# A hybrid decoder layer on 8 cores: own tiles taken as every fourth of the sequence, and two work streams woven into one program per engine

**Profiler page.** How to read it: one execution, slowest core, us unless ns; L and a number is a source line. 1 busy time by engine, 2 the same in 40 slices (tenths; PEclk the granted TensorE clock), 3 DMA queues, 4 the chain that set the end, 5 groups by cost and what they waited for, 6 DMA issues and landing times.

```text
span 1346.8 us, 22593 instructions; the slowest of 8 cores (1341.0 to 1346.8 us)
## 1 busy us (share of the span) xinstructions
PE 1203.5 (89%) x8657; PEld 836.1 (62%) x8657; DVE 751.8 (56%) x999; ACT 735.8 (55%) x1051; POOL 50.1 (4%) x82
## 2 busy tenths in 40 slices
PE   3778899999999977887889997979999999999996
PEld 1223344444444433556767876868888888888885
DVE  2789798999899688587546565213131313313131
ACT  3666577777778647668566766314233242423332
POOL 1001000000000000000001010100000000000000
PEclk9789899999999989988989999989999999999998
DMA  8365565324540422146758887960010101001000
GB/s 259 116 111 133 104 111 108 79 47 112 108 94 1 71 49 54 32 110 126 156 107 142 145 148 138 159 120 34 30 64 1 64 1 64 32 33 64 1 32 32
DMA packets 18571, 114.30 MB, mean 85 GB/s; under 512 B 2337, under 2 KB 2721, under 8 KB 11682
## 3 DMA queue, kind: packets, MB, share of 16 engines
q0 software_dynamic: 10976, 62.66, 28.4%
q1 hardware_dynamic: 7490, 50.20, 11.3%
HBM read 133.56 MB, written 33.55 MB: 124 GB/s over the span
## 4 chain that ended last, share of the span: by engine, by line
PE 62%; ACT 15%; DVE 10%; issue 8%; DMA 4%; ACTq 0%; DVEq 0%; SPq 0%; POOLq 0%
ACT mem L961 13%; PE pmem L935 12%; PE pmem L917 10%; PE pmem L920 10%; PE pmem L555 8%; PE pmem L549 5%; PE pmem L668 4%; DMA mem<-w_down 3%; DVE mem L1357 3%; DVE mem L1365 3%; PE pmem L578 2%; PE pmem L576 2%; ACT L961 2%; PE pmem L829 2%; PE pmem L626 2%
## 5 line engine op out<-in xcount | busy, mean ns | idle before, releaser
L961 ACT ACTIVATE mem<-pmem 128x512 f32<-128x512 f32 (+7 forms) x322 | 250.6, 800 | 434.2 <-PE pmem L920 194.2
L1365 DVE SCALAR_TENSOR_TENSOR mem<-mem 128x512 f32<-128x512 f32 (+4 forms) x472 | 315.8, 737 | 151.9 <-ACT mem L961 145.4
L961 ACT ACTIVATE mem<-mem 128x512 f32<-128x512 f32 (+7 forms) x342 | 291.2, 891 | 35.3 <-DMA mem<-xs 10.2
L1357 DVE TENSOR_TENSOR mem<-mem,pmem 128x512 bf16<-128x512 f32 (+1 forms) x96 | 69.6, 731 | 252.9 <-ACT mem L961 242.3
L1357 DVE TENSOR_TENSOR mem<-mem 128x1024 f32<-128x1024 f32 (+5 forms) x94 | 151.3, 1624 | 87.2 <-ACT mem L961 84.7
L917 PE MATMUL pmem<-mem 128*128 128x256 bf16 x1408 | 182.5, 273 | 0.0
L920 PE MATMUL pmem<-mem 128*128 128x256 bf16 x1408 | 182.5, 273 | 0.0
L555 PE MATMUL pmem<-mem 128*128 128x512 bf16 x640 | 158.2, 404 | 14.0 <-DVE mem L1357 14.0
L935 PE MATMUL pmem<-mem 128*128 128x256 bf16 x1408 | 158.9, 275 | 6.8 <-DMA mem<-w_down 6.8
L935 PEld LDWEIGHTS pmem<-mem 128*128 128x128 bf16 x1408 | 138.9, 99 | 24.4 <-issue 7.1
L961 ACT ACT_TABLE_LOAD x83 | 106.5, 1283 | 82.8 <-PE pmem L578 42.3
(11 more groups left out here) (83 smaller groups left out, 828.3 us busy)
## 6 DMA issues: line engine op xcount, KB each, us to landing
h1d<-mem POOLq DMA_DIRECT2D x16, 1024.0 KB, 9.3
mem<-h1d SPq DMA_DIRECT2D x16, 1024.0 KB, 4.9
mem<-xs POOLq DMA_DIRECT2D x13, 1024.0 KB, 10.0
outp<-mem SPq DMA_DIRECT2D x16, 512.0 KB, 2.8
mem<-xs SPq DMA_DIRECT2D x6, 1024.0 KB, 21.0
mem<-w_uvg SPq DMA_DIRECT2D x3, 2048.0 KB, 12.6
mem<-w_gate POOLq DMA_DIRECT2D x8, 704.0 KB, 16.5
mem<-w_up POOLq DMA_DIRECT2D x8, 704.0 KB, 17.0
```

The lines of the kernel that those rows point to most:

```text
L961: return e.activation(out=out, in_=in_, func=func, **kw)
L1357: return e.tensor_tensor(out=out, in0=a, in1=b, op=op)
L1365: return e.scalar_tensor_tensor(out=out, in0=a, scalar=s, in1=b, op0=op0, op1=op1)
```

**Old kernel.**

| | value |
|---|---|
| median of 3 runs | 1353.01 us (1349.07 to 1387.24) |
| profiled execution, its own time | 1348.38 us |
| its span, the slowest of 8 cores | 1346.8 us (others from 1341.0) |
| PE busy | 1203.5 us, 89%, 8657 matmuls |
| DVE busy / ACT busy | 751.8 us (56%) / 735.8 us (55%) |
| chain that ended last | PE 62%, ACT 15%, DVE 10%, issue 8%, DMA 4% |
| DMA moved | 114.30 MB, mean 85 GB/s |

**Reference program.**

```python
def rglru_group(xr, gr, ...):                 # 512 wide, runs over the whole sequence
    xc = causal_dwconv(xr, conv_w, conv_b)    # 4 taps
    r = sigmoid(blockdiag(xc) @ w_a + b_a)
    i = sigmoid(blockdiag(xc) @ w_x + b_x)
    log_a = -8.0 * r * softplus(-lam)
    a = exp(log_a); mult = sqrt(-expm1(2.0 * log_a))
    h = associative_scan(a, mult * (i * xc))  # along all 8192 positions
    return gelu(gr) * h

def token_mixer(h, ...):
    zu, zv, xr, gr = split(h @ w_in)          # 1024 -> 4 x 512
    y_g = gmlp_group(zu, zv, ...)             # chunks of 128 positions
    y_r = rglru_group(xr, gr, ...)
    return concat(rms_norm(y_g), rms_norm(y_r)) @ w_out

def reference(x, mem, ...):                   # x (2, 8192, 1024), mem (2, 256, 1024)
    y = token_mixer(rms_norm(h), ...);            h = h + rms_norm(y)
    y = mem_cross_attention(rms_norm(h), rms_norm(mem), w_q, w_kv, w_o)
    h = h + rms_norm(y)                       # 4 heads, 256 memory tokens
    y = swiglu(rms_norm(h), w_gate, w_up, w_down) # 1024 -> 2816 -> 1024
    return h + rms_norm(y)
```

**Modification.** A core j of four now owns tiles j, 4+j, 8+j and 12+j of its sequence. The stream is shifted by 3-j tiles of zeros, so that the own tiles are always tiles 3, 7, 11 and 15 of 16 (`own(t)`). Everything an own tile needs besides the scan (gMLP, gate input, output projection, attention, FFN) is one pass g of 0 to 3, at 512 positions per tile; `h1d` is gone. Each engine's program is two generators, the recurrence (`r`) and the own work (`w`), and a fixed string `ORDER` says how many steps of each follow one another.

The weights no longer stay resident: 28 slabs of 128x4096 bf16 pass through a ring of four buffers, each a full pass once per own tile. In pass 0 a slab is read as f32 from the input with a converting DMA (the first three by plain DMA and scaled on ScalarE), used, and also stored to DRAM as bf16 (`w_bf`); passes 1 to 3 read it from there. The gate bias is now the bias operand of the tanh, the filler matmuls are gone, and FFN matmuls have 512 columns instead of 256. The work tiles `thr` and `thi` are single instead of double, and own work and recurrence have PSUM banks of their own. The recurrence works channel group by channel group (halves and quarters of the 512), where before some steps covered all four at once.

The diff, cut to its core:

```diff
+ORDER = {
+    "PE": (
+        "10r 1w 2r 1w 12r 1w 2r 1w 2r 1w 12r 6w 4r 1w 2r 1w 3r 2w 5r 1w 4r 1w 8r 2w 2r 1w 1r 11w 2r 3w 2r 4w 2r 4w 1r "
...
+def interleave(order, streams):
+    for run in order.split():
+        for _ in range(int(run[:-1])):
+            next(streams[run[-1]], None)
+    for s in streams.values():
+        for _ in s:
+            pass
...
+        ring = [ar.alloc([4096], BF16) for _ in range(4)]
...
         def own(t):
+            return t % 4 == 3
...
+        runits = [("P", 0, c) for c in range(4)]
+        for t in range(NS):
+            if t + 1 < NS:
+                runits += [("P", t + 1, 0), ("P", t + 1, 1)]
+            runits += [("A", t, u) for u in range(8)]
+            if t + 1 < NS:
+                runits += [("P", t + 1, 2), ("P", t + 1, 3)]
+            if t == 3:
+                nr0 = len(runits)
+        rpos = {u: n for n, u in enumerate(runits)}
+
+        def rbank(n):
+            return (4, 5, 0, 1)[n % 4] if n < nr0 else 4 + n % 2
+
...
+        wunits = []
+        for g in range(NG):
+            wunits += [("UV", g, b) for b in range(4)] + [("GI", g, h) for h in range(2)]
+            wunits += [("SP", g, j) for j in range(2)] + [("TR", g, j) for j in range(2)]
+            if g == 0:
+                nw0 = len(wunits)
+            wunits += [("Y", g, i) for i in range(4)]
+            if g == 0:
+                wunits += [("K", 0, u) for u in range(4)]
+            wunits += [("Q", g, 0), ("Q", g, 1), ("Q", g, 2), ("S", g, 0), ("S", g, 1), ("Q", g, 3), ("T", g, 0)]
+            wunits += [("V", g, 0), ("V", g, 1), ("S", g, 2), ("S", g, 3), ("O", g, 0), ("O", g, 1), ("T", g, 1)]
+            wunits += [("V", g, 2), ("V", g, 3), ("O", g, 2), ("O", g, 3)]
+            wunits += [("G", g, f) for f in range(FC)] + [("D", g, u) for u in range(4)]
+        wpos = {u: n for n, u in enumerate(wunits)}
+
...
+        def loaded(n):
+
+            if n < 3:
+                return c_fw, KC * (n + 1)
+            if n < NK + NSL:
+                return wl[n % 4], 16 * sum(1 for m in range(n % 4, n + 1, 4) if m >= 3)
+            return wh[n % 4], 16 * ((n - NK - NSL) // 4 + 1)
...
+                for i in range(NSL):
+                    n = slab_no(0, i)
+                    e.wait_ge(*loaded(n))
+                    b = slab_bytes(n)
+                    e.dma_start(out=wb_d[i][:, b], in_=ring[n % 4][:, b]).then_inc(ww[n % 4], 16)
+                    yield
+                for g in range(1, NG + 1):
...
+                        if g < NG:
+                            n = NK + NSL * g + i
+                            e.wait_ge(w_mm, last_use(n - 4))
+                            e.wait_ge(ww[n % 4], 16 * (NSL // 4))
+                            b = slab_bytes(n)
+                            e.dma_start(out=ring[n % 4][:, b], in_=wb_d[i][:, b]).then_inc(wh[n % 4], 16)
...
+                for n in range(3, NK + NSL):
+                    i = slab_of(n)[1]
+                    if n >= 4:
+                        e.wait_ge(w_mm, last_use(n - 4))
+                        j = slab_of(n - 4)[1]
+                        if j >= 0:
+                            e.wait_ge(ww[n % 4], 16 * (j // 4 + 1))
+                    src = ws_d[n] if n < 24 else wdn_d[n - 24]
+                    e.dma_start(out=ring[n % 4][:, slab_bytes(n)], in_=src).then_inc(wl[n % 4], 16)
+                    yield
...
-            def busy(n):
-
-                e.wait_ge(*held[6])
-                for _ in range(n):
-                    e.matmul(ps[6], lhsT=ones1024, rhs=obig, start=True, stop=True)
-
...
-            def gates(t, h):
-                e.wait_ge(l_xcb, 2 * t + h + 1)
-                for kind, w_, b0 in (("R", wab, 0), ("I", wxb, 512)):
-                    p = unit(kind, t, h)
-                        e.matmul(p[:, j * NT:(j + 1) * NT], lhsT=biasT[0:33, b0 + c * 128:b0 + (c + 1) * 128],
...
+                def gate(t, u):
+                    p = bank("A", t, u)
+                    c = u // 2
+                    if t == 0:
+                        e.wait_ge(c_wab, 32)
+                    e.wait_ge(l_cb, 2 * t + c // 2 + 1)
+                    e.matmul(p, lhsT=(wab, wxb)[u % 2][:, c, :], rhs=xcb[:, c, :], start=True, stop=True).then_inc(l_gt, 1)
...
+                for t in range(NS):
+                    if t + 1 < NS:
+                        project(t + 1, 0)
+                        yield
+                        project(t + 1, 1)
+                        yield
+                    for u in range(8):
+                        gate(t, u)
+                        yield
+                    if t + 2 < NS:
+                        stat(t + 2, 0)
+                        yield
+                    if t + 1 < NS:
+                        project(t + 1, 2)
+                        yield
+                        project(t + 1, 3)
+                        yield
+                    if t + 2 < NS:
+                        stat(t + 2, 1)
+                        yield
+
+            def own_work():
+                done = [0, 0]
+
...
+                def f_gu(g, f):
+                    p = unit("G", g, f)
+                    need(g, 9 + f // 2)
+                    w_ = slab(g, 9 + f // 2)
+                    if f == 0:
+                        e.wait_ge(w_ap, 32 * g + 32)
+                    for w in range(2):
+                        for k in range(KC):
+                            c0 = 2048 * w + k * 256 + (f % 2) * 128
+                            ins = e.matmul(halves(p[:, w * NT:(w + 1) * NT]), lhsT=w_[:, c0:c0 + 128], rhs=chunk(xn, k),
+                                           start=(k == 0), stop=(k == KC - 1))
+                        if w == 0:
+                            yield
+                    ins.then_inc(w_mm, 1)
+                    yield
+
...
+                def f_down(g, u):
+                    p = unit("D", g, u)
+                    for jj in range(2):
+                        need(g, 20 + 2 * u + jj)
+                        w_ = slab(g, 20 + 2 * u + jj)
+                        for k in range(FC):
+                            if u == 0 and jj == 0 and (k == 0 or k >= 18):
...
+                def tanh(t, u):
+                    c = u // 2
+                    if t == 0 and u == 0:
+                        e.wait_ge(c_hb, 1)
+                    if t:
+                        e.wait_ge(l_sc, 4 * (t - 1) + c + 1)
+                    e.wait_ge(l_gt, 8 * t + u + 1)
+                    A((thr, thi)[u % 2][:, c, :], rps("A", t, u), AF.Tanh, scale=0.5,
...
+                def clamp(t, h):
+                    e.wait_ge(l_ea, 4 * t + 2 * h + 2)
+                    if t:
+                        e.wait_ge(l_h, t)
+                    if t and own(t - 1):
+                        e.wait_ge(w_pd, 2 * (t // 4 - 1) + 2)
+                    a = flat(thr[:, 2 * h:2 * h + 2, :])
+                    STT(flat(tm[:, 2 * h:2 * h + 2, :]), a, CL, a, ALU.min, ALU.mult).then_inc(l_cl, 1)
+
```

More of the change, by code:

```diff
@@ L98, in build_program @@
         ps = [pmem[:, 512 * i:512 * (i + 1)] for i in range(8)]
+        pair = [pmem[:, 1024 * r:1024 * (r + 1)] for r in range(2)]
         def sem(name):
@@ L105, in build_program @@
         ones1024 = ar.alloc([128], BF16)
+        ones512 = ar.alloc([128], BF16)
         ones1 = ar.alloc([128], BF16)
         ident = ar.alloc([128], BF16)
[L108 to L131, removed]
+        selc = ar.alloc([132], BF16)
@@ L141, in build_program @@
[L141 to L151, removed]
@@ L177, in build_program @@
[L177 to L185, removed]
@@ new lines, in build_program @@
+        sqw = [ar.alloc([1024], BF16) for _ in range(2)]
+        u_off = ar.off
+        ar.alloc([30720 // 4], F32)
+        krs = rsA[:, 0:256]
+        gu = ar.at(u_off, [4, 512], F32)
+        gv = [ar.at(u_off + 8192 + 2048 * r, [512], F32) for r in range(2)]
+        yb = [ar.at(u_off + 8192 + 2048 * r, [512], BF16) for r in range(2)]
+        vb = [ar.at(u_off + 12288 + 1024 * b, [512], BF16) for b in range(4)]
+        yrn = ar.at(u_off + 12288, [4, NT], BF16)
+        wsr = [ar.at(u_off + 16384 + 1024 * r, [512], BF16) for r in range(2)]
@@ new lines, in build_program @@
+        gg = ar.at(u_off + 18432, [4, NT], F32)
+        xq = ar.at(u_off + 18432, [2 * KC, NM], BF16)
+        yg = ar.at(u_off + 26624, [4, NT], BF16)
+        qT = ar.at(u_off, [2 * KC, NM], BF16)
+        oT = ar.at(u_off + 8192, [KC, NM], BF16)
+        pT = ar.at(u_off + 12288, [KC, NM], BF16)
+        pf = [ar.at(u_off + 16384 + 4096 * b, [D], F32) for b in range(2)]
+        pb = [ar.at(u_off + 24576 + 2048 * b, [D], BF16) for b in range(2)]
+        fact = ar.at(u_off, [FC, NT], BF16)
@@ new lines, in build_program @@
+        fsg = [ar.at(u_off + 22528 + 2048 * r, [NT], F32) for r in range(2)]
+        xf = [ar.at(yo_off, [2 * KC, NM], F32), ar.at(xa_off, [2 * KC, NM], F32)]
+        wxs = ar.at(u_off, [2 * KC, 256], F32)
```

(238 more changed lines are left out.)

2313 lines of the change are left out of this document (938 added, 1375 removed), and 13 rows, old and new, of the table ORDER.

**Effect.** New time over old: 1.0951, so slower.

The changed kernel takes 1477.75 us (median of 3 runs, 1476.92 to 1478.98) against 1353.01 us before: a ratio of 1.0951, with a 95% interval of 1.0906 to 1.0997. It is slower by 9.5%; 1225 us was forecast. In some runs one half of the chip's cores shows a lower clock and takes some per cent longer; ratios and intervals leave such runs out, so they are not the quotients of the medians.

What follows compares the result with a forecast made beforehand. TensorE was taken to bound the kernel. Start 155, middle 826, tail 230 and slab waits in pass 0 15 summed to 1226 us; predicted 1225 us, range 1165 to 1305 us.

Steps and rivals of the forecast that it cites:

- The middle runs at 93% busy: Between start and tail: 768 us of TensorE work at 93% busy takes 826 us.
- 1037.5 us of TensorE work: Whole kernel: TensorE's 1203.5 us busy less 166.0 us of dropped filler and bias matmuls.
- the ring: Pass 0, converting and storing weight slabs: 15 us added; later passes don't wait.
- the start: Before the first own tile, which needs scan tile 3: about 155 us, some 75 us of it useful TensorE work.
- the tail: After the last scan tile, pass 3 runs alone: 230 us, with 195 us of TensorE work.
- The strongest way to the other side: Two woven streams stall each other: middle 78% busy, pass 0 waits another 20 us, 1405 us total; slower given 0.07.
- The chance of 0.07: Whole kernel: probability given to the change making it slower.
- The work that goes: TensorE, whole kernel: dropping filler matmuls (115.6 us) and bias matmuls (50.4 us) removes 166.0 us.
- 35 us of gaps: Pass 3 after the last scan: norms and softmax with nothing to hide behind, some 35 us.
- The FFN's 131 us of TensorE work per tile: Pass 3 after the last scan: gate, up and down together cost 131 us per tile.
- the 10.9 us forecast from: Pass 0: a converting 1024 KB weight load lands in 10.9 us.

**Why the prediction was wrong.**

**The main cause.** The own work is now done one tile of 512 positions at a time, all of it in a row: gMLP, output projection, norm, q, scores, softmax, values, o, norm, FFN. That is a chain in which TensorE, ScalarE and VectorE hand over to each other, with no second tile of own work in flight, and the recurrence woven in filled its gaps only in part. With the recurrence left out completely, the four passes still took 1257 us, TensorE busy for 73% of them: in the second pass the part ahead of the FFN took 154 us, with TensorE busy for 90 us of it, VectorE for 71 and ScalarE for 62. With the own work left out instead, the recurrence took 586 us. The woven kernel's span of 1476 us is the 1257 us of own work and 219 us of recurrence that are not hidden.

The kernel before had its 497 us of FFN and 193 us of attention (pipelined over eight tiles of 256 rows), and a scan stage of 657 us with gMLP and projection in it, 71 us more than the 586 us of the recurrence in its new form. So what the own work adds to the recurrence was 71 + 193 + 497 = 761 us before, and is 1257 us when it runs by itself now: 496 us more, of which 422 lie ahead of the FFN (686 us in four passes, the start included, against 264) and 74 in the FFN (571 against 497). The weaving hides 367 us and would have had to hide more than 496. That the lost pipelining makes the passes so long is argued from these waits and stages; a version with two own tiles in flight was not run.

**"The middle runs at 93% busy."** This is the step that failed. The forecast took 1037.5 us of TensorE work, put a start and a tail aside, and let the rest run at 93%, as if nearly any wait of one stream were filled by the other. Measured, the middle took 1012 us, with TensorE busy for 800 of them, which is 79%; 768 us of work in 826 us were forecast. Of the miss of 251 us the middle has 186 us less the 15 us forecast for the ring, the start 56 and the tail 23. Over the whole kernel TensorE was busy for 1103.8 us and idle for 372, where the forecast implied 188 us idle. The recurrence by itself kept VectorE busy for 75% of its middle, and it wants VectorE and ScalarE just where the own work ahead of the FFN wants them too. Where TensorE alone is wanted, in gate and up, it hardly ran: in 77 us of such a stretch VectorE worked 16.8 us.

**"The strongest way to the other side"**, that both streams wait for each other and the middle runs at 78% busy, gave 1405 us. It had the right direction and nearly the measured 79%. Its cause was only part of it, as the own work has such waits with no other stream beside it. With only the order laid out anew, and all instructions and waits as they were, the kernel took 1431.5 us instead of 1477.8: the order is 46 us of the 125, and the better order left the kernel 6.3% slower than before, with 173 us of the recurrence not hidden. No order of the two streams should bring it under the 1257 us that the own work takes alone; how near one could come was not tested. The chance of 0.07 was far too low, since nothing had been read of how long one tile's chain is by itself. The trace before could have told: norms, softmax and the copies out of PSUM kept VectorE and ScalarE busy for 229 us between them in the 193 us of attention alone, and that with a second tile in flight.

**The work that goes** (filler 115.6 us and bias matmuls 50.4 us) was sized about rightly. TensorE's busy time fell by 99.7 us and not by 166.0, because the rest of its work ran at a lower clock: mean granted 0.864 instead of 0.956. Weighted with the clock granted at each moment, its busy time fell from 1155 to 990 us, about the 166 us that were forecast. That difference of 66 us is about what the clock has in the miss, and 66 us less would still leave the kernel slower than before. The Trainium skill, "TensorE: Matmul & The Clock Gate", Part 1, says that the throttled clock is the state at rest and activity releases it; the trace agrees, as the recurrence by itself, TensorE busy 46%, was granted 0.70. Dropping the filler was no mistake: the kernel before without its 472 filler matmuls took 1331.1 us, ratio 0.987, at a clock of 0.91. Putting 600 filler matmuls into the changed kernel raised the clock to 0.890 and the time by 70.5 us.

**The start and the tail.** 155 us were forecast until own work can finish its first mixing; the first projection started at 211.2 us. The fourth tile's scans fell between 175 and 200 us, some 40 us late. By itself the recurrence had the last of them at 168 us, so some 30 us of that come with the own work woven in. The tail was forecast at 230 us and took 253 us from the last scan to the end, with 190 us of TensorE work where 195 were forecast. It is the one place where I priced the chain, with 35 us of gaps; it has 63, of which 46 lie ahead of the FFN (122 us less 76 busy). The FFN's 131 us of TensorE work per tile were too many: the groups that they were added up from overlap. TensorE was busy for 478 us in the FFN stage of before, 120 per tile, and for 114 us of the tail's last 131.

**The ring** was rightly taken as nearly free: 15 us were forecast, and with the stores and the 84 later slab loads gone the kernel took 1472.8 us, 5 us less. The converting loads of the first pass were not tested by leaving them out. They landed in 17.2 us, more than the 10.9 us forecast from, and TensorE waited 3.2 us for them in all.

The Trainium skill, "Perfetto Trace Analysis", Optimization Strategy, says that where different engines are contended in different parts of a kernel, interleaving the parts may help. This kernel shows the other half: the scan stage and the FFN did differ (VectorE 523 of 657 us, TensorE 478 of 497 us), but the own work ahead of the FFN, which the change had to take along to interleave them, wanted all three engines in turn (90, 71 and 62 of 154 us) and was no longer pipelined over tiles.

**What to carry to other kernels.**

Before weaving two streams, time each by itself: the sum of TensorE work says little of the time if one stream is a chain. A stage that runs over several independent tiles hides its norms and softmax in them; a pass that carries one tile through all stages gives that up, and the other stream gives it back only as far as it fits into the gaps, here 367 of 586 us. And filler matmuls kept for the clock are to be measured, not believed: in the kernel before they cost 1.3%.

**What was not expected of the hardware.**

A higher granted clock bought no time in either kernel. Without filler the kernel before was granted 0.91 instead of 0.956, TensorE's other work took 42 us longer, and the kernel was still 1.3% faster (0.9851 to 0.9888). In the changed kernel, 600 filler matmuls of 512 columns, 150 us of TensorE time, took the clock from 0.864 to 0.890. They made the other work some 28 us shorter and the kernel 70.5 us longer, although TensorE had been idle for 372 us: only 51 us of the filler replaced idle time. In a fixed sequence, what stands ahead of a wait also delays what stands behind it. And 107 MB of DMA less (79.54 instead of 186.52) moved the time by 5 us.
